# Second block: the stage of the decay and forget rates, split between the gating stage and the end of the second projection

## The chip, the cores and the metric

The kernel runs on one core of one Trainium2 chip. The metric is the device time of one execution in microseconds, the median of several runs. A core has five engines that matter here: TensorE (PE; PEld is its weight load), VectorE (DVE), ScalarE (ACT), GpSimd (POOL) and SyncE (SP), which issues most DMAs. Each runs its own instructions in order; they meet only at semaphores and at the barriers that close a block of code.

## What is computed

The reference is a model of three transformer-like blocks on 512 tokens of width 1024. The change lies in the second, `hybrid_layer`, which projects its input and feeds four branches: a gated delta rule (A), a gated convolution (B), stick-breaking attention (C) and forgetting attention (D). The rates are small per-token gates for A and D:

```python
(qA, kA, vA, zA, aA, bA, glu, zB, qC, kC, vC, zC,
 qD, kD, vD, zD, fD, gates) = jnp.split(x @ w_in, SPLIT_POINTS, axis=-1)
gA = -jnp.exp(a_log) * jax.nn.softplus(aA + dt_bias)      # 4 heads
betaA = jax.nn.sigmoid(bA)                                # 4 heads
oA = gated_delta_rule(qA, kA, vA, gA, betaA)
g_lin, g_gate = jnp.split(glu, 2, axis=-1)
hB = causal_dwconv(g_lin * jax.nn.sigmoid(g_gate), conv_dw) + conv_dw_bias   # 31 taps
hB = jax.nn.silu(layer_norm(hB, conv_ln_g, conv_ln_b))
log_f = jax.nn.log_sigmoid(fD + forget_bias)              # 8 heads
oD = forgetting_attention(qD, kD, vD, log_f)
```

Everything is float32; large products are made in three passes from a leading and a rest part of each operand.

## The kernel before

Work is cut into stages. A stage (`Core.stage`, line 113) has its own tiles and semaphores and holds one block of code per engine; the block ends with a barrier of all engines, and no instruction of the next stage starts before it. Only DMAs whose semaphores outlive a stage (`FirstUnit`, line 563) run across.

`second_projections` (line 2327) is the part around the change. It runs these stages one after the other:

- `proj2a`, a `project` call (line 611). For each section it loads weight units in turn into two slots, splits them, multiplies and evicts. Its first section evicts through Sigmoid into `wide` (line 2350), the following ones copy, and the last, `w2_rates`, copies 16 columns per token into `rate` (line 2359). SyncE's list of loads can end with a function `then`, called in its queue behind the last load (in `project`, behind the loop over sections).
- `glu`, a small stage: SyncE issues the first weight unit of the next projection (`w_z.load`), VectorE multiplies the four chunks of `wide` by `lin` (line 2373), GpSimd clears the pad (line 2378).
- `proj2b`, a `project` call over 14 weight units. ScalarE begins by masking the first unit as soon as its DMA has landed (line 741), then makes the leading parts of the input (line 748). Its evictions are Silu for eight units (line 836) and scaled copies for the last six (line 2388 is the last section's). `between=convolutions(...)` puts convolution steps into VectorE's list: for each unit `n`, `part(dve, n)` runs ahead of the split of the next unit. Units 0 to 10 carry the 31 taps of branch B (lines 2202, 2204), units 10 to 13 the four taps of branch A (line 2215). Behind unit 13 there is no split left.
- `rates` (line 1613), a stage of its own: SyncE loads 16 biases, broadcast to all partitions; VectorE adds them (lines 1645, 1647, 1649); ScalarE takes Exp of the decay parameter, Abs, Exp, and Sigmoid for `beta` (lines 1634 to 1639); VectorE then closes softplus by a series of dependent steps on 128x48 values (lines 1651 to 1662), each of which waits for the one before it, and writes `log_f` and `g`.
- `conv_ln`, a `feature_norm` call (line 271): SyncE issues the first unit of the third projection, ScalarE takes Silu of a third of `short` (`aside`, line 318), loads the Sqrt table (line 321), scales the mean (line 324); TensorE sums columns (line 347) and spreads the mean (line 354).
- `proj2c`, the third projection, behind a barrier like the rest.

`Steps` (line 135) is the helper that makes an engine wait for its own last instruction. ScalarE's function tables are loaded by `ACT_TABLE_LOAD` instructions that stand in the trace at the line of the function that needs them; the program's source does not write them, but for two preloads.

Of the kernel before, what the change touches and what calls it, by code (L numbers as in the profile page):

```python
# [12 lines left out]
ALU = mybir.AluOpType  # L13
ACT = mybir.ActivationFunctionType
AX_X = mybir.AxisListType.X

P = 128
T = 512
TT = T // P
# [1590 lines left out]
                each(dve, body, begin)  # L1610


def rates(k, raw, g, beta, log_f):

    nc = k.nc
    H, F = GDN_HEADS, 8
    W = H + F
    with k.stage("rates") as (sb, sem):  # L1620
        bias = sb("bias", [P, 2 * H + F])
        y, mag, e, s, s2, p = (sb(x, [P, TT, W]) for x in ("y", "mag", "e", "s", "s2", "p"))
        rate = sb("rate", [P, H])
        landed, biased, exped, own, other = (sem(x) for x in (
            "biases_landed", "y_ready", "exp_ready", "vector_steps", "scalar_steps"))
        with nc.Block() as block:
            @block.sync
            def _(sp):
                sp.dma_start(bias[:, :], k.dram["rate_biases"][0:1, :].broadcast_to([P, 2 * H + F])).then_inc(landed, 16)

            @block.scalar
            def _(act):
                act.wait_ge(landed, 16)
                act.activation(rate[:, :], bias[:, W:W + H], ACT.Exp).then_inc(exped, 1)
                act.wait_ge(biased, 1)
                act.activation(mag[:, :, :], y[:, :, :], ACT.Abs).then_inc(other, 1)
                act.wait_ge(other, 1)
                act.activation(e[:, :, :], mag[:, :, :], ACT.Exp, scale=-1.0).then_inc(exped, 1)
                act.activation(beta[:, :, :], raw[:, :, H:2 * H], ACT.Sigmoid).then_inc(exped, 1)

            @block.vector
            def _(dve):
                step = Steps(dve, own)
                dve.wait_ge(landed, 16)
                step.then(dve.tensor_tensor(y[:, :, 0:H], raw[:, :, 0:H],
                                            bias[:, 0:H].unsqueeze(1).broadcast_to([P, TT, H]), ALU.add))
                step.do(dve.tensor_tensor(y[:, :, H:W], raw[:, :, 2 * H:2 * H + F],
                                          bias[:, H:W].unsqueeze(1).broadcast_to([P, TT, F]), ALU.add))
                dve.tensor_scalar(y[:, :, H:W], y[:, :, H:W], -1.0, None, ALU.mult).then_inc(biased, 1)
                dve.wait_ge(exped, 3)  # L1650
                step.do(dve.tensor_scalar(s[:, :, :], e[:, :, :], 2.0, None, ALU.add))
                step.do(dve.reciprocal(s[:, :, :], s[:, :, :]))
                step.do(dve.tensor_tensor(s[:, :, :], s[:, :, :], e[:, :, :], ALU.mult))
                step.do(dve.tensor_tensor(s2[:, :, :], s[:, :, :], s[:, :, :], ALU.mult))
                step.do(dve.tensor_scalar(p[:, :, :], s2[:, :, :], 1.0 / 15, None, ALU.mult))
                for n in (13, 11, 9, 7, 5, 3):
                    step.do(dve.scalar_tensor_tensor(p[:, :, :], p[:, :, :], 1.0 / n, s2[:, :, :], ALU.add, ALU.mult))
                step.do(dve.scalar_tensor_tensor(p[:, :, :], p[:, :, :], 1.0, s[:, :, :], ALU.add, ALU.mult))
                step.do(dve.tensor_scalar(p[:, :, :], p[:, :, :], 2.0, None, ALU.mult))
                step.do(dve.scalar_tensor_tensor(p[:, :, :], y[:, :, :], 0.0, p[:, :, :], ALU.max, ALU.add))  # L1660
                step.then(dve.tensor_scalar(log_f[:, :, :], p[:, :, H:W], -1.0, None, ALU.mult))
                step.do(dve.scalar_tensor_tensor(g[:, :, :], p[:, :, 0:H], -1.0,
                                                 rate[:, :].unsqueeze(1).broadcast_to([P, TT, H]), ALU.mult, ALU.mult))


def stick_breaking(k, q, keys, v, out, log_f, minus_f, x_parts):
# [660 lines left out]
def second_projections(k, y, short, fox, q_d, k_d, v_d, q_c, k_c, v_c, g, beta, log_f, w_glu, x_high):  # L2327

    nc = k.nc
    pad = CONV_K - 1  # L2330
    acc = k.h[:, 0:4, :]
    with ExitStack() as ctx:
        def sb(what, shape):
            return ctx.enter_context(k.tensor(f"second_{what}", shape, F32))

        wide = sb("wide", [P, 4, pad + T])
        rate = sb("rates", [P, TT, 2 * GDN_HEADS + 8])
        lin = k.h[:, 4:8, :]

        def scaled(dst, scale):  # L2340
            return lambda eng, n, ps: eng.activation(at(dst, n), ps, ACT.Copy, scale=scale)

        def plain(dst):
            return scaled(dst, 1.0)

        def silu_of(first):
            return activates_to(y[:, first:first + 4, :], ACT.Silu)

        def opened(eng, n, ps):
            return eng.activation(at(wide, n)[:, pad:pad + T], ps, ACT.Sigmoid)  # L2350

        d = k.dram

        raw = [q_c, k_c, v_c]
        project(k, "proj2a", [
            Section(d["w2_glu_gate"], 1, KD, k.x, opened, "scalar"),
            Section(d["w2_glu_lin"], 1, KD, k.x, plain(lin), "scalar"),
            *[Section(d["w2_qkv_a"][n:n + 1], 1, KD, k.x, plain(raw[n]), "scalar") for n in range(3)],
            Section(d["w2_rates"], 1, KD, k.x, lambda eng, n, ps: eng.activation(rate[:, n, :], ps, ACT.Copy), "scalar",
                    width=2 * GDN_HEADS + 8, by_tokens=True),  # L2360
        ], room={"leading": [a[:, 0:8, :].rearrange("p n t -> p (n t)") for a in (short, fox)], "parts": [y[:, 0:8, :], y[:, 8:16, :]]}, first=w_glu)
        w_z = first_unit(k, "proj2b", Section(d["w2_z_a"], 2, KD, None, None, None, chunks=2))
        with k.stage("glu") as (sb2, sem):
            opened_, cleared = sem("glu_opened"), sem("pad_cleared")
            with nc.Block() as block:
                @block.sync
                def _(sp):
                    w_z.load(sp, sem)

                @block.vector  # L2370
                def _(dve):
                    for n in range(4):
                        dve.tensor_tensor(wide[:, n, pad:pad + T], wide[:, n, pad:pad + T], lin[:, n, :],
                                          ALU.mult).then_inc(opened_, 1)

                @block.gpsimd
                def _(pool):
                    pool.memset(wide[:, :, 0:pad], 0.0).then_inc(cleared, 1)

        def raw_chunk(n):  # L2380
            return raw[n // 4][:, n % 4, :]

        class Raw:
            def __getitem__(self, key):
                return raw_chunk(key[1])[:, key[2]]

        def values(dst):
            return lambda eng, n, ps: eng.activation(dst[:, n % TT, n // TT * 2 * P:(n // TT + 1) * 2 * P], ps, ACT.Copy)

        x_parts = Parts(Halves(k.over("x_leading_low", k.h[:, 4:8, :], [P, 4, T]), k.over("x_leading_high", x_high[:, :, :], [P, 4, T])),  # L2390
                        k.over("x_rest", k.x[:, :, :], [P, KD, T]))
        project(k, "proj2b", [
            Section(d["w2_z_a"], 2, KD, k.x, silu_of(0), "scalar", chunks=2),
            Section(d["w2_z_b"], 2, KD, k.x, silu_of(4), "scalar", chunks=2),
            Section(d["w2_z_c"], 2, KD, k.x, silu_of(8), "scalar", chunks=2),
            Section(d["w2_z_d"], 2, KD, k.x, silu_of(12), "scalar", chunks=2),
            Section(d["w2_q_d"], 2, KD, k.x, scaled(q_d, DH ** -0.5), "scalar", chunks=2),
            Section(d["w2_k_d"], 2, KD, k.x, plain(k_d), "scalar", chunks=2),
            Section(d["w2_v_d"], 2, KD, k.x, values(v_d), "scalar", width=2 * P, by_tokens=True),
        ], between=convolutions(k, Raw(), wide, acc, short, 14), room={"given": x_parts}, first=w_z)  # L2400
        rates(k, rate, g, beta, log_f)
        chunks = [acc[:, n, :] for n in range(4)]
        w_qc = first_unit(k, "proj2c", Section(d["w2_q_c"], 2, KD, None, None, None, chunks=2))
        feature_norm(k, "conv_ln", [(chunks, chunks, [k.p("conv_ln_g", n) for n in range(4)])], 1.0 / 512,
                     "eps_2", then=w_qc.load, shift=[k.p("conv_ln_b", n) for n in range(4)], center=True, func=ACT.Silu,
                     times=[(y[:, 4 + n, :], acc[:, n, :]) for n in range(4)], aside=[short[:, n, :] for n in range(GDN_QKV)])
# [1365 lines left out]
```

## Time and profile before

| what | value |
|---|---|
| median of 3 runs | 3543.5 us |
| the three runs | 3542.44, 3543.5, 3554.76 us |
| the profiled execution | 3547.47 us |
| its span, first to last instruction | 3545.6 us |
| mean granted TensorE clock | 0.93 of full speed |
| PE / DVE / ACT / POOL busy | 90% / 61% / 41% / 7% |
| the stretch of the change, from `glu` to `conv_ln` | about 871 to 1050 us of the span |

A share of busy time is a mean over stages with different limits, so the stretch is read by itself: first the busy time by stage, then each engine's timeline, where the bracket behind an instruction gives the idle time before it and what ended it. Timelines merge neighbouring equal instructions (x4 is four of them, with their common length). Start times are microseconds from the start of the span; lengths are microseconds too.

### The profile page before, as it was taken

The page shows a single profiled execution, that of the slowest core. Times are in us where ns is not written, and L with a number is a line of the kernel's source. Part 1 is how long each engine was busy: PE and PEld are TensorE (multiplying, and loading weights), DVE is VectorE, ACT ScalarE, POOL GpSimd, SP SyncE. Part 2 cuts the span into 40 slices and gives each one's busy share as a digit, 9 for nine tenths or more (in the row PEclk, how much of TensorE's full clock was granted, in tenths as well). Part 3 has the DMA queues.
Part 4 walks back from the last instruction along what each step waited for, and adds up shares of the span by engine and source line. Part 5 has one row for each costly group of instructions (what it writes and reads, how often), then busy time and mean ns, then how long its engine had stood idle before and what let it go on. Part 6 is the DMA issues. An engine that isn't in the chain of part 4 may idle for free. (4 is left out here: it accounts for less than half of the span.)

```text
span 3545.6 us, 47051 instructions
## 1 busy us (share of the span) xinstructions
PE 3179.3 (90%) x16596; PEld 2386.2 (67%) x16596; DVE 2165.2 (61%) x2939; ACT 1449.0 (41%) x1995; POOL 254.3 (7%) x195
## 2 busy tenths in 40 slices
PE   7888899999978978899987977968999999999996
PEld 5756787877867567788755845755667667667664
DVE  4375766333973364554455385456788878878875
ACT  1263222011232431210123144336777777777773
POOL 0000000000000000000000000001221222212211
PEclk9889999998989887899988978969999999999998
DMA  5411222232322000122255201039999999999994
GB/s 167 159 31 36 83 95 95 91 94 66 91 64 68 17 2 10 55 97 98 88 232 183 88 1 45 24 116 405 397 403 404 383 401 396 384 396 397 392 389 174
DMA packets 192379, 631.03 MB, mean 178 GB/s; under 512 B 13608, under 2 KB 114088, under 8 KB 137216
## 3 DMA queue, kind: packets, MB, share of 16 engines
q1 hardware_dynamic: 184096, 599.53, 44.7%
q0 software_dynamic: 7536, 26.48, 2.9%
q10 hardware_dynamic: 624, 3.33, 0.2%
q8 instruction: 83, 1.36, 0.2%
q14 instruction: 40, 0.33, 0.0%
HBM read 605.64 MB, written 26.27 MB: 178 GB/s over the span
## 5 line engine op out<-in xcount | busy, mean ns | idle before, releaser
L500 DVE TENSOR_TENSOR experts_rest<-experts_weights,experts_leading 128x2048 fp32r<-128x2048 f32 x322 | 736.5, 2287 | 147.8 <-ACT experts_leading L3344 143.1
L3344 ACT CAST experts_leading<-experts_weights 128x2048 fp32r<-128x2048 f32 x323 | 610.4, 1899 | 104.0 <-PE psum L508 57.6
L3201 PE MATMUL psum<-experts_leading,experts_xT_few 128*128 128x512 f32 x384 | 154.1, 401 | 6.2 <-DVE experts_xT_few L500 6.2
L506 PE MATMUL psum<-experts_leading,experts_xT_leading 128*128 128x512 f32 x384 | 152.0, 396 | 0.0
L3202 PE MATMUL psum<-experts_rest,experts_xT_few 128*128 128x512 f32 x384 | 151.8, 395 | 0.0
L507 PE MATMUL psum<-experts_rest,experts_xT_leading 128*128 128x512 f32 x384 | 151.3, 394 | 0.0
L508 PE MATMUL psum<-experts_leading,experts_xT_rest 128*128 128x512 f32 x384 | 150.2, 391 | 0.0
L506 PE MATMUL psum<-ff_up_source_leading,ff_up_leading 128*128 128x512 f32 x352 | 140.6, 399 | 10.0 <-DVE ff_up_source_rest L500 10.0
L507 PE MATMUL psum<-ff_up_source_rest,ff_up_leading 128*128 128x512 f32 x352 | 139.1, 395 | 0.0
L508 PE MATMUL psum<-ff_up_source_leading,ff_up_rest 128*128 128x512 f32 x352 | 138.6, 394 | 0.0
L3145 POOL DMA_INDIRECT expert_sums<-experts_y,experts_targets x32 | 85.4, 2670 | 716.3 <-ACT experts_y L3418 405.6
L3209 PE MATMUL psum<-experts_weights,experts_xT_few_whole 128*64 128x512 f32 x256 | 118.9, 608 | 0.0
L3296 PE MATMUL psum<-experts_weights,experts_xT_whole 128*128 128x512 f32 x256 | 116.7, 599 | 0.0
L1566 ACT ACTIVATE merge_gate<-psum,parameters 128x512 f32<-128x512 f32 x32 | 22.1, 690 | 208.2 <-PE psum L508 208.2
L506 PE MATMUL psum<-erge_gate_source_leading,merge_leading 128*128 128x512 f32 x256 | 101.3, 396 | 6.4 <-DVE merge_gate_source_rest L500 4.7
L506 PE MATMUL psum<-experts_leading,experts_hidden_leading 128*128 128x512 f32 x256 | 105.1, 410 | 0.0
L3228 PE MATMUL psum<-experts_leading,experts_hidden_leading 128*128 128x512 f32 x256 | 103.6, 405 | 0.0
L3369 ACT ACTIVATE experts_hidden_leading<-psum 128x128 fp32r<-128x128 f32 (+1 forms) x128 | 42.4, 331 | 146.7 <-PE psum L3175 145.9
L507 PE MATMUL psum<-experts_rest,experts_hidden_leading 128*128 128x512 f32 x256 | 101.5, 396 | 0.0
L508 PE MATMUL psum<-erge_gate_source_leading,merge_rest 128*128 128x512 f32 x256 | 101.3, 396 | 0.0
L507 PE MATMUL psum<-merge_gate_source_rest,merge_leading 128*128 128x512 f32 x256 | 101.3, 396 | 0.0
L3229 PE MATMUL psum<-experts_rest,experts_hidden_leading 128*128 128x512 f32 x256 | 100.9, 394 | 0.0
(846 smaller groups left out, 7725.0 us busy)
## 6 DMA issues: line engine op xcount, KB each, us to landing
experts_weights<-in_w_up SPq DMA_DIRECT2D x259, 1024.0 KB, 12.3
experts_weights<-in_w_down SPq DMA_DIRECT2D x128, 1024.0 KB, 10.8
ada_unit<-in_w_ada SPq DMA_DIRECT2D x12, 2048.0 KB, 17.4
merge_first<-in_w_merge SPq DMA_DIRECT2D x16, 768.0 KB, 4.4
merge_weights<-in_w_merge SPq DMA_DIRECT2D x16, 768.0 KB, 4.1
ff_up_first<-in_w_up SPq DMA_DIRECT2D x11, 1024.0 KB, 4.8
ff_up_weights<-in_w_up SPq DMA_DIRECT2D x11, 1024.0 KB, 4.8
down_first<-in_w_down SPq DMA_DIRECT2D x8, 704.0 KB, 4.9
```

What stands on the lines that cost most here:

```text
L500: return dve.tensor_tensor(out, src, leading.bitcast(F32), ALU.subtract)
L506: pe.matmul(out, lh, rh, start=start, stop=False)
L507: pe.matmul(out, lh, rl, start=False, stop=False)
L508: return pe.matmul(out, ll, rh, start=False, stop=stop)
L3145: pool.indirect_dma_start(out=sums, out_offset=bass.IndirectOffsetOnAxis(ap=targets[rows_of(s), s:s + 1], axis=0), in_=y[rows_of(s), :, :] ...
L3201: pe.matmul(unit_bank(0, u), few_x[:, kk, :], high[:, n, :], start=kk == 0, stop=False)
L3202: last = pe.matmul(unit_bank(0, u), few_x[:, kk, :], low[:, n, :], start=False, stop=ends)
L3209: last = pe.matmul(unit_bank(0, u)[0:FEW, :], few_whole[:, KD // 2 + n, :], w[:, n, :], start=False, stop=n == KD // 2 - 1, skip_group_che ...
L3228: pe.matmul(k.bank(2 + u), hidden.leading[:, kk, :], high[:, n, :], start=kk == 0, stop=False)
L3229: last = pe.matmul(k.bank(2 + u), hidden.leading[:, kk, :], low[:, n, :], start=False, stop=kk == KD - 1)
L3296: last = pe.matmul(unit_bank(1, 0), x_whole[:, kk, :], w[:, n, :], start=False, stop=kk == KD - 1)
L3344: act.copy(leading(s, h), weights.half(h)).then_inc(masked, 1)
```

## The change

The stage `rates` is dissolved into a class with four methods, and its tiles are allocated for the whole of `second_projections`. `load` issues the biases' DMA and waits for its landing at the end of SyncE's queue in `proj2a`. `open_vector` and `open_scalar` run in the stage `glu`: VectorE's three opening steps stand ahead of its four products, ScalarE's four functions are alone there, with Sigmoid now first. `close` holds VectorE's closing steps and runs in `proj2b` behind the last tap, at unit 13. The arithmetic of each instruction is unchanged.

```diff
-def rates(k, raw, g, beta, log_f):
...
+class Rates:
...
+    def load(self, sp, sem):
+        landed = sem("rate_biases_landed")
+        sp.dma_start(self.bias[:, :], self.k.dram["rate_biases"][0:1, :].broadcast_to([P, 2 * GDN_HEADS + 8])).then_inc(landed, 16)
+        sp.wait_ge(landed, 16)
+
+    def open_vector(self, dve, own, biased):
...
+        step.then(dve.tensor_tensor(y[:, :, 0:H], raw[:, :, 0:H], bias[:, 0:H].unsqueeze(1).broadcast_to([P, TT, H]), ALU.add))
+        step.do(dve.tensor_tensor(y[:, :, H:W], raw[:, :, 2 * H:2 * H + F], bias[:, H:W].unsqueeze(1).broadcast_to([P, TT, F]),
+                                  ALU.add))
+        dve.tensor_scalar(y[:, :, H:W], y[:, :, H:W], -1.0, None, ALU.mult).then_inc(biased, 1)
+
+    def open_scalar(self, act, biased, other):
+
+        H, F = GDN_HEADS, 8
+        act.activation(self.beta[:, :, :], self.raw[:, :, H:2 * H], ACT.Sigmoid).then_inc(other, 1)
+        act.activation(self.rate[:, :], self.bias[:, H + F:2 * H + F], ACT.Exp).then_inc(other, 1)
+        act.wait_ge(biased, 1)
+        act.activation(self.mag[:, :, :], self.y[:, :, :], ACT.Abs).then_inc(other, 1)
+        act.wait_ge(other, 3)
+        act.activation(self.e[:, :, :], self.mag[:, :, :], ACT.Exp, scale=-1.0).then_inc(other, 1)
+
+    def close(self, dve, own):
...
+        step.do(dve.tensor_scalar(s[:, :, :], e[:, :, :], 2.0, None, ALU.add))
+        step.do(dve.reciprocal(s[:, :, :], s[:, :, :]))
...
+        step.then(dve.tensor_scalar(self.log_f[:, :, :], p[:, :, H:W], -1.0, None, ALU.mult))
+        step.do(dve.scalar_tensor_tensor(self.g[:, :, :], p[:, :, 0:H], -1.0,
+                                         self.rate[:, :].unsqueeze(1).broadcast_to([P, TT, H]), ALU.mult, ALU.mult))
...
+        rates = Rates(k, sb, rate, g, beta, log_f)
...
-        ], room={"leading": [a[:, 0:8, :].rearrange("p n t -> p (n t)") for a in (short, fox)], "parts": [y[:, 0:8, :], y[:, 8:16, :]]}, first=w_glu)
+        ], room={"leading": [a[:, 0:8, :].rearrange("p n t -> p (n t)") for a in (short, fox)], "parts": [y[:, 0:8, :], y[:, 8:16, :]]}, first=w_glu, then=rates.load)
...
+                @block.scalar
+                def _(act):
+                    rates.open_scalar(act, biased, other)
...
                 def _(dve):
+                    rates.open_vector(dve, own, biased)
                     for n in range(4):
...
+        def beside(sem):
+            convolve, own = convolutions(k, Raw(), wide, acc, short, 14)(sem), sem("rate_steps")
+
+            def part(dve, n):
+                convolve(dve, n)
+                if n == 13:
+                    rates.close(dve, own)
+            return part
...
-        ], between=convolutions(k, Raw(), wide, acc, short, 14), room={"given": x_parts}, first=w_z)
-        rates(k, rate, g, beta, log_f)
+        ], between=beside, room={"given": x_parts}, first=w_z)
```

## Rows read from the trace of the kernel before

**Rows 1.** The page's first line: the span.

```profile
span 3545.6 us, 47051 instructions
```

**Rows 2.** Table by stages: busy us and instructions per engine, clock, DMA.

```profile
core 0: us, PE busy (x) PEld busy (x) DVE busy (x) ACT busy (x) POOL busy (x), PEclk, DMA share, GB/s
...
1039.90:1049.60 9.70, 0.00 (x0) 0.00 (x0) 3.82 (x19) 3.55 (x7) 0.00 (x0) 0.71 0.01 1
1049.60:1055.00 5.40, 1.97 (x36) 1.58 (x36) 0.00 (x0) 5.12 (x8) 0.29 (x1) 0.50 0.68 191
```

**Rows 3.** Timeline of ScalarE, 1039 to 1055: start, length, instruction, idle before.

```profile
1039.59 0.38 ACT L2388 ACTIVATE second_fox<-psum 128x256 f32<-128x256 f32 x1 [2.51 <-PE psum L508]
1040.25 1.28 ACT L1634 ACT_TABLE_LOAD   x1 [0.27 <-PEq L665]
1042.72 0.20 ACT L1634 ACTIVATE rates_rate<-rates_bias 128x4 f32<-128x4 f32 x1 [1.19 <-DMA rates_bias<-in_rate_biases]
...
1045.08 0.22 ACT L1639 ACTIVATE second_beta<-second_rates 128x16 f32<-128x16 f32 x1
1049.65 1.28 ACT L318 ACT_TABLE_LOAD   x1 [4.36 <-PEq L1626]
1050.95 2.19 ACT L318 ACTIVATE second_qkv<-second_qkv 128x512 f32<-128x512 f32 x4
```

**Rows 4.** Timeline of VectorE, 1032 to 1049.

```profile
1032.02 2.74 DVE L2215 SCALAR_TENSOR_TENSOR second_qkv<-second_v_stick,parameters,second_qkv 128x509 f32<-128x509 f32 x4
1042.72 0.18 DVE L1645 TENSOR_TENSOR rates_y<-second_rates,rates_bias 128x16 f32<-128x16 f32 x1 [7.96 <-DMA rates_bias<-in_rate_biases]
...
1043.03 0.18 DVE L1649 TENSOR_SCALAR rates_y<-rates_y 128x32 f32<-128x32 f32 x1
1045.32 0.19 DVE L1651 TENSOR_SCALAR rates_s<-rates_e 128x48 f32<-128x48 f32 x1 [2.11 <-ACT second_beta L1639]
...
1049.00 0.17 DVE L1662 SCALAR_TENSOR_TENSOR second_g<-rates_p,rates_rate 128x16 f32<-128x16 f32 x1
```

**Rows 5.** Timeline of SyncE's queue, 838 to 876: its DMA issues.

```profile
838.48 0.81 SPq L677 DMA_DIRECT2D proj2a_weights<-in_w_rates  x2
871.10 1.26 SPq L580 DMA_DIRECT2D proj2b_first<-in_w_z_a  x2
873.92 1.55 SPq L677 DMA_DIRECT2D proj2b_weights<-in_w_z_a  x2
```

**Rows 6.** Timelines of ScalarE, then VectorE, around the gating, 870 to 883.

```profile
870.66 0.18 ACT L2359 ACTIVATE second_rates<-psum 128x16 f32<-128x16 f32 x1 [3.23 <-PE psum L726]
875.44 1.06 ACT L741 ACTIVATE proj2b_leading<-proj2b_first 128x1024 fp32r<-128x1024 f32 x1 [4.60 <-DMA proj2b_first<-in_w_z_a]
...
881.51 1.99 ACT L760 ACTIVATE proj2b_leading<-proj2b_weights 128x1024 fp32r<-128x1024 f32 x2
...
871.15 2.50 DVE L2373 TENSOR_TENSOR second_wide<-second_wide,normed 128x512 f32<-128x512 f32 x4 [41.14 <-PEq L665]
```

**Rows 7.** Instructions of line 1566: count, ns min/median/max, first and last start.

```profile
L1566 ACT ACTIVATE ple_gate<-psum,parameters x8: 688/690/692, 1784.5 to 1832.7; 128x512 f32<-128x512 f32 x8
L1566 ACT ACT_TABLE_LOAD  x4: 1283/1283/1283, 1459.6 to 1511.0; - x4
```

**Rows 8.** Timelines of TensorE: the opening at 878, then 1049 to 1075.

```profile
878.58 0.77 PE L506 MATMUL psum<-x_leading_low,proj2b_leading 128*128 128x512 f32 x1 [7.95 <-DVE x_rest L500]
...
883.41 0.43 PE L508 MATMUL psum<-x_leading_low,proj2b_rest 128*128 128x512 f32 x1
...
1049.69 1.93 PE L347 MATMUL psum<-normed,constants 128*32 128x128 f32 x32 [10.14 <-PEq L1626]
1054.96 0.81 PE L354 MATMUL psum<-conv_ln_mean,conv_ln_first_rows 32*128 32x128 f32 x8 [3.34 <-ACT conv_ln_mean L324]
...
1070.97 0.76 PE L506 MATMUL psum<-x_leading_low,proj2c_leading 128*128 128x512 f32 x1 [8.91 <-DVE proj2c_rest L500]
...
1074.52 0.45 PE L508 MATMUL psum<-x_leading_low,proj2c_rest 128*128 128x512 f32 x1
```

More of the change, by code:

```diff
@@ L1610, in _ @@
                 each(dve, body, begin)
-def rates(k, raw, g, beta, log_f):
[L1617 to L1663, printed above, removed]
@@ new lines, with __init__ @@
+class Rates:
+    def __init__(self, k, sb, raw, g, beta, log_f):
+        self.k, self.raw, self.g, self.beta, self.log_f = k, raw, g, beta, log_f
+        H, F = GDN_HEADS, 8
+        self.bias = sb("rate_biases", [P, 2 * H + F])
+        self.y, self.mag, self.e, self.s, self.s2, self.p = (sb(f"rate_{x}", [P, TT, H + F]) for x in ("y", "mag", "e", "s", "s2", "p"))
+        self.rate = sb("rate", [P, H])
+    def load(self, sp, sem):
[3 more added lines that the diff above has]
+    def open_vector(self, dve, own, biased):
+        H, F = GDN_HEADS, 8
+        W, y, raw, bias = H + F, self.y, self.raw, self.bias
+        step = Steps(dve, own)
+        step.then(dve.tensor_tensor(y[:, :, 0:H], raw[:, :, 0:H], bias[:, 0:H].unsqueeze(1).broadcast_to([P, TT, H]), ALU.add))
[3 more added lines that the diff above has]
+    def open_scalar(self, act, biased, other):
+        H, F = GDN_HEADS, 8
+        act.activation(self.beta[:, :, :], self.raw[:, :, H:2 * H], ACT.Sigmoid).then_inc(other, 1)
[5 more added lines that the diff above has]
+    def close(self, dve, own):
+        H, F = GDN_HEADS, 8
+        W, y, e, s, s2, p = H + F, self.y, self.e, self.s, self.s2, self.p
+        step = Steps(dve, own)
+        step.do(dve.tensor_scalar(s[:, :, :], e[:, :, :], 2.0, None, ALU.add))
+        step.do(dve.reciprocal(s[:, :, :], s[:, :, :]))
+        step.do(dve.tensor_tensor(s[:, :, :], s[:, :, :], e[:, :, :], ALU.mult))
+        step.do(dve.tensor_tensor(s2[:, :, :], s[:, :, :], s[:, :, :], ALU.mult))
+        step.do(dve.tensor_scalar(p[:, :, :], s2[:, :, :], 1.0 / 15, None, ALU.mult))
+        for n in (13, 11, 9, 7, 5, 3):
+            step.do(dve.scalar_tensor_tensor(p[:, :, :], p[:, :, :], 1.0 / n, s2[:, :, :], ALU.add, ALU.mult))
+        step.do(dve.scalar_tensor_tensor(p[:, :, :], p[:, :, :], 1.0, s[:, :, :], ALU.add, ALU.mult))
+        step.do(dve.tensor_scalar(p[:, :, :], p[:, :, :], 2.0, None, ALU.mult))
+        step.do(dve.scalar_tensor_tensor(p[:, :, :], y[:, :, :], 0.0, p[:, :, :], ALU.max, ALU.add))
+        step.then(dve.tensor_scalar(self.log_f[:, :, :], p[:, :, H:W], -1.0, None, ALU.mult))
+        step.do(dve.scalar_tensor_tensor(self.g[:, :, :], p[:, :, 0:H], -1.0,
+                                         self.rate[:, :].unsqueeze(1).broadcast_to([P, TT, H]), ALU.mult, ALU.mult))
@@ L2364, in second_projections @@
             opened_, cleared = sem("glu_opened"), sem("pad_cleared")
+            own, biased, other = sem("vector_steps"), sem("y_ready"), sem("scalar_steps")
             with nc.Block() as block:
```

## The prediction

> **What bounds the kernel now.** I read the page first. The span of the profiled execution is 3545.6 us [rows 1]; the execution took 3547.47 us, so 1.9 us lie around the span. TensorE is busy for most of it, but the change touches one short stretch, so the share over the whole span decides nothing. The next view is the table by stages [rows 2]: from 1039.9 to 1049.6 TensorE does nothing at all, VectorE is busy 3.82 us and ScalarE 3.55 us, and hardly a byte moves. This is the rates stage, and it stands alone: the stages are closed by barriers, so the projection before it has ended and the normalization behind it has not begun.
>
> The timelines of the engines show the chain inside it [rows 3, 4]. The last product's eviction ends at 1039.97 (1039.59 + 0.38). At 1040.25 ScalarE begins to load a table and SyncE issues the biases, which land at 1042.72; VectorE has waited 7.96 us by then. Three small VectorE steps lead to ScalarE's Abs and Exp, ScalarE loads another table for Sigmoid, VectorE waits 2.11 us more, and a run of 16 dependent steps goes from 1045.32 to 1049.17. The normalization's first ScalarE instruction starts at 1049.65. The whole 9.40 us from 1040.25 to 1049.65 lies on the path; nothing in it is bound by throughput.
>
> Behind it the normalization is bound by ScalarE at first: a table load at 1049.65, activations from 1050.95, and TensorE waits 3.34 us for the mean that ScalarE makes after them [rows 3, 8]. TensorE's column sums began at 1049.69 and took 1.93 us, so they were done by 1051.62, well before.
>
> **What the change removes.** The stage goes, and with it its two barriers. If its work finds cover elsewhere, the normalization starts where the rates stage started: 1049.65 - 1040.25 = 9.40 us less.
>
> A table load goes too. Before, the Sigmoid for beta is the last function ahead of the normalization, so Silu's table is loaded again at 1049.65. After the change, the last table function ahead of it is the Silu of the projection, followed by copies alone. Whether a loaded table survives stage ends is seen at another place: one line takes Sigmoid for the merge gates and, two stages on with a projection of copies between, 8 times for the next gates from 1784.5; all four loads of that line lie between 1459.6 and 1511.0 [rows 7]. The table survived two stage ends, so I take the load as gone. From its start to the first activation is 1050.95 - 1049.65 = 1.30 us, and since TensorE waits for ScalarE there, all of it counts. If it stays, the term is 0.
>
> The Trainium skill, "ScalarE: Activation LUTs", section "What ACT_TABLE_LOAD costs", prices a switch at 1283 ns and a drain of about 1380 ns, 2.66 us in total. The load's length is that of the row, but the next activation follows at once; by the page the two terms would make 9.40 + 2.66 = 12.06 us and a median of 3531.4, and the load that the change puts beside the gating would also be dearer. No drain shows in the row, so the row decides.
>
> **What it moves ahead: the biases.** The DMA is put at the end of SyncE's queue in the first projection, with a wait for its landing. That queue's last issue is at 838.48 and takes 0.81 us [rows 5]; with the 2.47 us that the biases took from the stage's start to use (1040.25 to 1042.72, [rows 3]) they are there by about 841.8. Behind the waiting SyncE only the stage's end is queued, and ScalarE's last eviction there starts at 870.66 [rows 6]. Cost 0, under 28 us of cover. Without that cover it would cost at most 2.5 us.
>
> **What it moves beside the gating.** ScalarE gets Sigmoid, Exp, Abs and Exp with one table load (Sigmoid's table is still loaded from the gate's own section). The same set of work with one load ran from 1042.72 to 1045.30 (1045.08 + 0.22), so about 2.58 us [rows 3]: from 871.1 to 873.7. VectorE gets the three opening steps ahead of its four products. They took 1042.72 to 1043.21 (1043.03 + 0.18), 0.49 us [rows 4]. The products then end at 871.15 + 2.50 + 0.49 = 874.14 instead of 873.65 and remain what closes the stage [rows 6].
>
> What waits behind them? SyncE's first unit is issued at 871.10, at the head of its queue, unchanged. ScalarE's first step in the second projection waits for this unit to land and starts at 875.44 [rows 5, 6]. SyncE issued the second unit 0.27 us after the products' end, at 873.92, so stage end and entry cost 0.27 us: now 874.41, which leaves 1.03 us before 875.44. The second unit is issued 0.49 us later. The first needed 4.34 us from issue to use; by that the second is there at 873.92 + 0.49 + 1.55 + 4.34 = 880.3, before ScalarE takes it at 881.51 [rows 5, 6]. Cost 0. If that cover fails, as it would with a second table load of 1.30 us (ScalarE then ends at 875.0, the stage's end follows at 875.3), the cost is still near 0; for a stage that overruns by as much as both loads and the 0.49 us I put the upper bound at 1.3 us. A gain is excluded, since the landing is not moved.
>
> **What it moves behind the last tap.** VectorE ends its last taps at 1034.76 (1032.02 + 2.74), and no further split is queued behind them. The closing steps took 1045.32 to 1049.17, 3.85 us; placed here they end at about 1038.7, or 1.3 us before the last eviction's end at 1039.97 [rows 3, 4]. They wait for nothing but each other: ScalarE's Exp lies 160 us back. Cost 0; if every step took a third longer, it would be just uncovered, and the worst is the whole 3.85 us.
>
> **Smaller terms, bounded.** The normalization's products now follow 0.3 to 1 us after the projection instead of after 10 us of idleness. The granted clock was 0.50 from 1049.6 on, that is 1.2 GHz [rows 2]. At 2.4 GHz the spread of 0.81 us [rows 8] and the like one behind it would be halved and the tail of the square sums shortened by some 0.3 us, an estimate: 0.4 + 0.4 + 0.3 = 1.1 us less. I take 0, since the later products lie behind waits longer than themselves, and keep 1.1 us for the range. The next projection starts cold before and after, with nine us of idleness ahead of it; its slow matmuls lasted from 1070.97 to 1074.52 (3.55 us), those of the projection before from 878.58 to 883.41 (4.83 us) [rows 8]. At half speed the difference costs (4.83 - 3.55) / 2 = 0.64 us; it may fall either way.
>
> **The sum.** -9.40 - 1.30 = -10.70 us. Against the profiled execution that is 3547.5 - 10.7 = 3536.8 us. The median of the three runs shown, 3543.5, is 4.0 us below that execution; against it I get 3532.8 us. Nothing later runs by absolute time: every later transfer is issued inside a stage, so the shift is kept to the end.
>
> **Rivals.**
> - *The table is loaded again.* For it: each of four passes over one loop loaded its table anew [rows 7]; against it: the next loops did not, and no loop stands in the stretch. Gain 9.40, median 3534.1.
> - *The opening of the second projection is late.* ScalarE or VectorE overruns 875.44. For it: only 1.03 us of slack. Gain 10.7 - 1.3 = 9.4, again 3534.1.
> - *The change doesn't hide the second half.* The closing steps end behind the last eviction. For it: 1.3 us of slack in a chain of 16 steps. Gain 10.7 - 3.85 = 6.85 at worst, 3536.7.
> - *The clock stays high through the normalization.* TensorE stays awake there. Gain 10.7 + 1.1 = 11.8, median 3531.7; with the cold start of the next projection saved too (3.55 / 2 = 1.8), 3529.9. Against it: an idle gap of 8.91 us remains ahead of that projection [rows 8]. The Trainium skill, "TensorE: Matmul & The Clock Gate", section "Why this matters for your kernels", says that idle gaps between bursts of matmuls drop the clock; by that the removed gap speaks for this rival, and the trace agrees in that the clock was 0.50 behind a gap of 10.14 us.
> - *Slower: the granted clock of the later stages.* Everything behind 1040 moves against the moments at which the clock rises. Two cold starts differ by 0.64 us already [rows 8], and unchanged runs lie between 3542.44 and 3554.76. If most runs fall late, as one of three did, the price is 3554.76 - 3543.5 = 11.3 us and the time 3532.8 + 11.3 = 3544.1, slower than before by 0.6 us; it decides from 10.7 us of added cold time on, some 17 starts at the dear end.
>
> **How the numbers follow.** Forecast 0.70, table again 0.07, late opening 0.05, closing uncovered 0.06, clock high 0.06, clock later slower 0.06. The first five lie between 3529.9 and 3536.8. The low end is the high clock's 3529.9 less the 1.1 us by which the fastest run lies under the median, 3529; the high end takes in the profiled execution's 3536.8 and half the way from there to the slow run's 3544.1, so 3541. A measurement of this kernel can tell about 0.5%, 17.7 us, from no change; the gain is 0.3%. So: faster by over 0.5% 0.03 (the gain plus a favourable clock), within 0.5% 0.96, slower 0.01.
>
> **What would show it.** After the change, the normalization's first Silu follows the last eviction by 0.3 us with no table load before it; TensorE's gap there is about 0.8 us instead of 10.14; VectorE's closing chain lies between the last tap and the last eviction and ends 1 us before it; ScalarE's first step in the second projection still waits for its DMA and TensorE still starts there 7.5 us after the first unit's issue, 871.10 to 878.58. Wrong would be a VectorE step ending behind the last eviction, a start of the second projection later than 879, or a stretch behind the normalization that is longer than before at the same clock.

## The result and the profile after

| | before | after |
|---|---|---|
| median of the runs | 3543.5 us | 3527.75 us |
| lowest and highest run | 3541.36 and 3554.76 us | 3524.81 and 3533.13 us |
| ratio, 95% interval | | 0.9947 (0.9933 to 0.9962) |
| span of the profiled execution | 3545.6 us | 3525.9 us |
| mean granted clock in it | 0.930 | 0.933 |

The forecast was 3532.8 us in a range of 3529 to 3541. The time lies 1.25 us below the range: 15.75 us less between the medians, some 19 us by the ratio, where 10.7 were forecast.

ScalarE's timeline answers to [rows 3, 6]. Columns: start, length, instruction, and in brackets the idle time before it and what ended it:

```profile
875.62 0.22 ACT L1644 ACTIVATE second_beta<-second_rates 128x16 f32<-128x16 f32 x1 [0.28 <-PEq L665]
875.85 1.28 ACT L1645 ACT_TABLE_LOAD   x1
877.14 0.20 ACT L1645 ACTIVATE second_rate<-second_rate_biases 128x4 f32<-128x4 f32 x1
...
877.51 0.24 ACT L1649 ACTIVATE second_rate_e<-second_rate_mag 128x48 f32<-128x48 f32 x1
879.98 1.06 ACT L741 ACTIVATE proj2b_leading<-proj2b_first 128x1024 fp32r<-128x1024 f32 x1 [2.23 <-DMA proj2b_first<-in_w_z_a]
...
1044.32 0.38 ACT L2400 ACTIVATE second_fox<-psum 128x256 f32<-128x256 f32 x1 [2.47 <-PE psum L508]
1044.99 2.19 ACT L318 ACTIVATE second_qkv<-second_qkv 128x512 f32<-128x512 f32 x4 [0.29 <-PEq L665]
...
1048.60 0.26 ACT L324 ACTIVATE conv_ln_mean<-psum 128x128 f32<-128x128 f32 x1
```

Beside the gating, ScalarE takes Sigmoid without a load, loads one table, and is done at 877.75; it then still waits 2.23 us for its DMA. At the other end the last eviction ends at 1044.70, the normalization's Silu starts at 1044.99 with no load ahead of it, and the mean is scaled at 1048.60. From the end of the last eviction to that mean it was 1054.56 - 1039.97 = 14.59 us before; it is 1048.60 - 1044.70 = 3.90 us now: 10.69 us less, where 10.70 were forecast.

VectorE's timeline, which answers to [rows 4, 6]:

```profile
875.64 0.18 DVE L1636 TENSOR_TENSOR second_rate_y<-second_rates,second_rate_biases 128x16 f32<-128x16 f32 x1 [41.16 <-PEq L665]
...
876.04 2.49 DVE L2385 TENSOR_TENSOR second_wide<-second_wide,normed 128x512 f32<-128x512 f32 x4
...
1036.69 2.71 DVE L2220 SCALAR_TENSOR_TENSOR second_qkv<-second_v_stick,parameters,second_qkv 128x509 f32<-128x509 f32 x4
1039.44 0.19 DVE L1656 TENSOR_SCALAR second_rate_s<-second_rate_e 128x48 f32<-128x48 f32 x1
...
1043.12 0.17 DVE L1667 SCALAR_TENSOR_TENSOR second_g<-second_rate_p,second_rate 128x16 f32<-128x16 f32 x1
```

The opening steps delay the four products by 0.40 us (875.64 to 876.04). The closing steps start as soon as the last tap ends and are done at 1043.29, 1.41 us ahead of the last eviction's end.

SyncE's queue, which answers to [rows 5]:

```profile
843.16 0.81 SPq L677 DMA_DIRECT2D proj2a_weights<-in_w_rates  x2
844.01 0.43 SPq L1628 DMA_DIRECT2D second_rate_biases<-in_rate_biases  x1
875.58 1.27 SPq L580 DMA_DIRECT2D proj2b_first<-in_w_z_a  x2
```

The biases are issued right behind the last unit of the first projection, 31 us ahead of their use. TensorE, which answers to [rows 8]:

```profile
883.12 0.77 PE L506 MATMUL psum<-x_leading_low,proj2b_leading 128*128 128x512 f32 x1 [8.01 <-DVE x_rest L500]
...
1045.01 1.08 PE L347 MATMUL psum<-normed,constants 128*32 128x128 f32 x32 [0.73 <-PEq L665]
1049.00 0.81 PE L354 MATMUL psum<-conv_ln_mean,conv_ln_first_rows 32*128 32x128 f32 x8 [2.91 <-ACT conv_ln_mean L324]
```

The second projection opens 7.54 us after its first unit's issue (875.58 to 883.12; it was 7.48, 871.10 to 878.58), and its slow matmuls lasted to 888.4, 5.2 us. The gap ahead of the normalization's column sums is 0.73 us instead of 10.14, and the sums took 1.08 us instead of 1.93.

So the stretch did what was forecast, and the rest lies behind it. Two tables by stages show where. Each row runs from the first product of one stage to the first of a later one: from the second projection to the spread of the normalization's mean, from there to stick-breaking attention, to the delta rule, to its scan, to the merge, to the experts, to the end. Columns: stretch, its length, busy us and instructions of PE, PEld, DVE, ACT and POOL, granted clock, DMA share, GB/s. Before:

```profile
878.58:1054.96 176.38, 161.27 (x800) 134.12 (x801) 151.25 (x225) 56.39 (x78) 0.29 (x1) 0.95 0.28 80
1054.96:1143.20 88.24, 75.58 (x441) 62.65 (x441) 29.67 (x35) 21.94 (x37) 0.00 (x0) 0.89 0.20 61
1143.20:1291.40 148.20, 126.39 (x845) 83.95 (x845) 75.16 (x188) 74.93 (x120) 1.40 (x1) 0.90 0.05 15
1291.40:1394.58 103.18, 75.54 (x1486) 67.97 (x1486) 52.26 (x126) 18.98 (x48) 0.52 (x1) 0.83 0.01 2
1394.58:1451.00 56.42, 48.44 (x209) 41.70 (x209) 25.60 (x68) 15.75 (x52) 0.00 (x0) 0.54 0.08 29
1451.00:2389.10 938.10, 802.05 (x4263) 618.43 (x4263) 488.50 (x769) 229.46 (x393) 11.96 (x19) 0.91 0.27 95
2389.10:3545.60 1156.50, 1109.70 (x4536) 762.13 (x4536) 896.77 (x758) 814.47 (x808) 237.12 (x161) 0.98 0.97 379
```

After:

```profile
883.10:1049.00 165.90, 160.86 (x801) 133.78 (x801) 150.87 (x222) 51.60 (x72) 0.29 (x1) 0.98 0.29 83
1049.00:1137.50 88.50, 75.84 (x441) 62.87 (x441) 29.66 (x35) 21.94 (x37) 0.00 (x0) 0.89 0.21 64
1137.50:1283.40 145.90, 124.31 (x846) 82.64 (x845) 75.20 (x188) 74.91 (x120) 1.40 (x1) 0.91 0.04 15
1283.40:1383.41 100.01, 72.59 (x1485) 65.39 (x1485) 52.34 (x126) 18.95 (x48) 0.52 (x1) 0.82 0.01 2
1383.41:1429.30 45.89, 37.48 (x209) 32.10 (x209) 25.08 (x68) 15.77 (x52) 0.00 (x0) 0.72 0.11 35
1429.30:2366.80 937.50, 801.22 (x4262) 617.88 (x4263) 488.62 (x769) 229.50 (x393) 11.67 (x19) 0.91 0.27 95
2366.80:3525.90 1159.10, 1111.89 (x4536) 763.31 (x4536) 896.56 (x758) 814.06 (x808) 235.51 (x161) 0.98 0.97 378
```

The stretch of the change is 10.48 us shorter (176.38 to 165.90). Then the clock enters. The scan, with the same 209 products, lasted 56.42 us at a mean clock of 0.54 and lasts 45.89 us at 0.72: 10.53 us. The two stretches ahead of it are 2.30 and 3.17 us shorter. On the other side the program stood 4.5 us later when the second projection opened (883.1 against 878.58), in code that is nearly the same in both, and the experts took 2.6 us longer. Together: +4.5 - 10.5 + 0.3 - 2.3 - 3.2 - 10.5 - 0.6 + 2.6 = -19.7 us, the difference of the spans.

The scan is a chain: for each of eight chunks, TensorE multiplies the state, VectorE corrects, TensorE multiplies twice, VectorE updates the state. Whatever TensorE's clock costs there lies on the path. In the trace of before TensorE waits 2.44 us for the cleared state, begins the scan at the full clock of 2.4 GHz, falls to half of it, 1.2 GHz, about 1 us later, and stays there for 44 us while it is busy without a break (by the profile, which models the ends of products). The scan's first products, with the idle time before them, and two rows of the table:

```profile
1394.58 1.27 PE L2115 MATMUL psum<-delta_scan_state,delta_w_q 128*128 128x128 f32 x8 [2.44 <-POOL delta_scan_state L2094]
...
1394.58:1395.40 0.82, 0.82 (x7) 0.82 (x8) 0.08 (x1) 0.00 (x0) 0.00 (x0) 1.00 0.74 172
1396.10:1440.00 43.90, 43.90 (x182) 38.12 (x182) 17.85 (x53) 10.07 (x35) 0.00 (x0) 0.50 0.03 11
```

### The profile page after: what moved, and what is told of

The parts are those of the page before. It is cut to its first block and busy times, and to the rows that moved or that the text cites. A ratio compares the mean times of both kernels' runs of the same rounds, so it can differ in the third digit from the quotient of the medians.

```text
span 3525.9 us, 47034 instructions
## 1 busy us (share of the span) xinstructions
PE 3168.4 (90%) x16596; PEld 2375.0 (67%) x16596; DVE 2164.4 (61%) x2939; ACT 1446.0 (41%) x1993; POOL 252.4 (7%) x195
## 6 DMA issues: line engine op xcount, KB each, us to landing
experts_weights<-in_w_down SPq DMA_DIRECT2D x128, 1024.0 KB, 10.7
```

## The experiments

The theory after the result, A: the change gives its 10.7 us, and the rest is the granted clock of later stages, the scan's above all. The rival, B: the changed program gains elsewhere by something other than the clock.

**The clock of the scan held up, in both kernels.** Six products of constants run ahead of the scan, where TensorE stands idle for the stage's change; their results are overwritten.

```diff
+                for _ in range(6):
+                    pe.matmul(k.bank(6), k.c("ident"), k.const[:, 0:BANK], start=True, stop=True)
                 pe.wait_ge(cleared, 1)
                 for n in range(N):
```

> The kernel before, with six extra 128x512 products of constants ahead of the delta rule's scan, so that TensorE does not stand idle there and the scan begins at 2.4 GHz. Theory A (what lies beyond the forecast 10.7 us is the granted clock of the scan, which in the trace of before was 1.2 GHz for the whole scan): the scan runs at 2.4 GHz throughout, about 27 us instead of 47; the six products cost about 4.5 us, so some 10 to 15 us less than before, 3529 to 3534 us. Theory B (the extra gain comes from something else in the changed program, such as its code or places): nothing follows from the clock of the scan for the difference of the pair; this kernel alone may gain the same.

Measured: 3536.61 us median, against 3545.14 for the kernel before beside it. The scan, by the table by stages, and TensorE's six products ahead of it (two records for each):

```profile
1396.10:1433.60 37.50, 28.77 (x210) 24.11 (x208) 25.10 (x68) 15.77 (x52) 0.00 (x0) 0.91 0.07 22
...
1390.88 5.39 PE L2108 MATMUL psum<-constants 128*128 128x512 f32 x12 [1.72 <-PEq L1880]
```

> The changed kernel with the same six products ahead of the scan. Theory A: its scan runs at 2.4 GHz throughout too, so the difference to warm_before is the forecast 10.7 us within 1.5 us, the time about 3519 to 3524 us. Theory B: the difference to warm_before stays at the 16 to 18 us that the plain pair shows.

Measured: 3526.25 us. The scan, and the six products ahead of it:

```profile
1389.70:1427.20 37.50, 28.77 (x210) 24.10 (x208) 25.11 (x68) 15.77 (x52) 0.00 (x0) 0.91 0.07 22
...
1382.49 7.36 PE L2113 MATMUL psum<-constants 128*128 128x512 f32 x12 [1.71 <-PEq L1885]
```

With the products run straight into it, both scans last 37.50 us at 0.91. The difference of the pair is 3536.61 - 3526.25 = 10.4 us: the forecast gain, as A has it. Resampling the recorded runs puts the difference of the means at 10.5 us, between 7.6 and 13.5 in 95 of 100 draws, so B's 16 to 18 us fall; that the gain is 10.7 within 1.5 is more than these runs can tell. Both medians are some 2.5 us above A's range. For that no cause is shown: the products took 7.36 us in the changed kernel's trace, where they began at the low clock, but 5.39 us in that of before, where the granted clock was 1.00 from 1390 to 1396, against the 4.5 us of the guess.

**The moments of before, with the changed program.** 46 dependent steps on VectorE stand in for the removed stage.

```diff
+        with k.stage("pad") as (sb2, sem):
+            own, scratch = sem("pad_steps"), sb2("scratch", [P, TT, GDN_HEADS + 8])
...
+                    for _ in range(46):
+                        step.do(dve.tensor_scalar(scratch[:, :, :], rates.p[:, :, :], 2.0, None, ALU.mult))
         chunks = [acc[:, n, :] for n in range(4)]
```

> The changed kernel with a stage of 46 dependent small VectorE steps between the second projection and the normalization: it lasts 10.7 us, as long as what the change removes, so all that follows stands at the moments of before, with the changed program's code. Theory A, if the scan's clock hangs on those moments: back to the kernel before, 3542 to 3545 us. Theory B: 3527.75 + 10.7 = 3538.4 us, 5 us below before.

Measured: 3538.13 us. The scan by the table, and ScalarE's timeline at the start of the normalization (the bracket's idle time begins with the last eviction's end):

```profile
1393.30:1439.20 45.90, 37.48 (x209) 32.11 (x209) 25.12 (x68) 15.80 (x52) 0.00 (x0) 0.72 0.10 35
...
1052.30 2.19 ACT L318 ACTIVATE second_qkv<-second_qkv 128x512 f32<-128x512 f32 x4 [11.03 <-PEq L2424]
```

The pad lasts as wanted: 11.03 us from the last eviction's end to the Silu, 10.74 more than in the changed kernel. The time rises by 10.4 and no more; the scan stays at 45.9 us. (The spans of the two traces differ by 9.7 us: 10.6 more in the stretch, 3.0 more in stick-breaking attention, 3.3 less ahead of the second projection.) So A in its simple form is wrong: the moment at which the later stages begin, counted from the second projection, does not alone set their clock. The moment counted from the start of the span is not ruled out: there this scan began at 1393.30, 1.28 us ahead of that of before. The number is B's, but nothing here speaks for B's cause: the scan's clock is still 0.72 instead of 0.54.

**The table term alone.** Silu's table is loaded in the rates stage of the kernel before, beside VectorE's closing steps.

```diff
                 act.activation(beta[:, :, :], raw[:, :, H:2 * H], ACT.Sigmoid).then_inc(exped, 1)
+                act.preload_act_table(ACT.Silu)
```

> The kernel before with Silu's table loaded at the end of ScalarE's list in the rates stage, beside VectorE's closing steps: the table term alone. Forecast: no table load at the head of the normalization, 1.3 us less from the last eviction to the mean, 3542.2 us if the clock later falls the same way. If the table were loaded again all the same: no change in that stretch, 3543.5 us.

Measured: 3544.05 us against 3545.14; the ratio 1.0 (0.9991 to 1.0009) can't tell 1.3 us. ScalarE's timeline tells it:

```profile
1043.01 0.38 ACT L2389 ACTIVATE second_fox<-psum 128x256 f32<-128x256 f32 x1 [2.51 <-PE psum L508]
...
1048.81 1.28 ACT L1640 ACT_TABLE_LOAD   x1
1053.16 2.19 ACT L318 ACTIVATE second_qkv<-second_qkv 128x512 f32<-128x512 f32 x4 [3.07 <-PEq L1626]
...
1056.77 0.26 ACT L324 ACTIVATE conv_ln_mean<-psum 128x128 f32<-128x128 f32 x1
```

The loads stand beside VectorE's steps, the normalization begins with Silu itself, and from the last eviction's end (1043.39) to the mean it is 13.38 us instead of 14.59: 1.21 less, the table term.

**The half beside the gating alone.** The closing steps get a stage of their own behind the projection.

```diff
                 convolve(dve, n)
-                if n == 13:
-                    rates.close(dve, own)
...
+        with k.stage("close") as (sb2, sem):
...
+                    rates.close(dve, own)
```

> The changed kernel with the closing steps not behind the last tap but in a stage of their own between the projection and the normalization: the half beside the gating alone. Forecast: 3.85 us of steps and about 0.5 us of stage lie on the path again, so 4.4 us more than the changed kernel from the last eviction to the normalization, 3532 us if the clock behind it falls as in the changed kernel; the opening of the second projection as in the changed kernel. If the half behind the tap were worth nothing: 3527.75 us.

Measured: 3537.37 us. The scan by the table, then ScalarE's timeline behind the new stage:

```profile
1388.50:1440.30 51.80, 43.62 (x208) 37.47 (x208) 25.29 (x68) 15.70 (x52) 0.00 (x0) 0.60 0.09 30
...
1047.17 2.19 ACT L318 ACTIVATE second_qkv<-second_qkv 128x512 f32<-128x512 f32 x4 [4.65 <-PEq L2422]
```

From the last eviction's end to the Silu it is 4.65 us instead of 0.29: 4.36 more, as forecast for this half. But the time rose by 9.6 us; the scan is longer by 5.9 (51.80 against 45.89), at 0.60.

**The cover of the closing steps.** They run twice behind the last tap.

```diff
                 if n == 13:
                     rates.close(dve, own)
+                    rates.close(dve, again)
```

> The changed kernel with the closing steps run twice behind the last tap: the cover by itself. In the changed kernel they end at 1043.29 and the last eviction at 1044.70, 1.4 us later. Forecast: the second run takes 3.85 us more, ends 2.4 us behind the eviction, and the normalization starts 2.4 to 2.6 us later, 3530.3 us. If the steps stretched beside the products: later than that.

Measured: 3535.39 us. The scan by the table, ScalarE at the normalization's start (the last eviction ended at 1044.14), and VectorE's last step of the first and of the second set:

```profile
1386.30:1436.50 50.20, 41.94 (x209) 36.18 (x209) 25.32 (x68) 15.75 (x52) 0.00 (x0) 0.65 0.09 32
...
1045.60 2.19 ACT L318 ACTIVATE second_qkv<-second_qkv 128x512 f32<-128x512 f32 x4 [1.46 <-PEq L665]
...
1041.02 0.17 DVE L1667 SCALAR_TENSOR_TENSOR second_g<-second_rate_p,second_rate 128x16 f32<-128x16 f32 x1
...
1044.90 0.17 DVE L1667 SCALAR_TENSOR_TENSOR second_g<-second_rate_p,second_rate 128x16 f32<-128x16 f32 x1
```

The second set takes 3.88 us (1041.19 to 1045.07), and the normalization starts 1.46 us after the last eviction's end instead of 0.29. That is 1.17 us and not the 2.4 forecast, because in this execution VectorE was done with the first set 2.95 us ahead of the last eviction (1041.19 against 1044.14) instead of 1.41. The cover is there, and it is between 1.4 and 3 us wide. The time, however, rose by 7.6 us, and again the scan is longer, by 4.3 us. The projection itself was slower too: from its first product to the last eviction's end it took 163.70 us instead of 161.58, and TensorE's clock was 0.52 from 1010 to 1012, where it stood at 1.00 in the changed kernel's trace.

**The same with the clock of the scan held up.**

Both edits shown above together: the six products and the doubled closing steps.

> The changed kernel with the closing steps twice and the six products ahead of the scan. The closing steps alone moved the normalization by 1.2 us, but the time rose from 3528 to 3535.4 us. Theory A (the 6 us beyond those 1.2 are the granted clock of the delta rule's scan): with the clock held up there, 1.2 us over warm_after's 3526.25, 3527.5 us, within 1.5. Rival C (the second set of steps costs time elsewhere): 3532 us or more.

Measured: 3528.05 us, 1.8 us over the kernel with the six products alone. The scan by the table, and ScalarE at the normalization's start:

```profile
1394.00:1431.50 37.50, 28.77 (x210) 24.10 (x208) 25.08 (x68) 15.75 (x52) 0.00 (x0) 0.91 0.07 22
...
1047.92 2.19 ACT L318 ACTIVATE second_qkv<-second_qkv 128x512 f32<-128x512 f32 x4 [2.98 <-PEq L665]
```

By the medians, the 6 us that the second set seemed to cost are gone with the scan's cold clock. That speaks against C, but the five runs lie between 3525.20 and 3536.03 us and do not exclude it. The normalization starts 2.98 us after the last eviction instead of 0.29, 2.69 more: in this execution the second set costs what was forecast for it, 2.4 to 2.6 us.

**Second traces of both kernels.** The scan by the table, first of the kernel before, then of the changed one.

> The kernel before, for a second trace of it. Open: does the clock of the delta rule's scan differ from one execution to the next of one kernel, or does each kernel have its own? If it is drawn anew in each execution, the scan lasts 46 us in some traces of this kernel and 56 in others; if it belongs to the kernel, 56 us again.

Measured: 3543.9 us in one execution.

```profile
1397.60:1448.70 51.10, 42.90 (x208) 37.06 (x209) 25.29 (x68) 15.73 (x52) 0.00 (x0) 0.63 0.09 32
```

> The changed kernel, for a second trace of it. If the scan's clock is drawn anew in each execution, 46 us or 56 us; if it belongs to the kernel, 46 us again.

Measured: 3528.07 us in one execution.

```profile
1383.40:1429.20 45.80, 37.43 (x208) 32.01 (x208) 25.04 (x68) 15.71 (x52) 0.00 (x0) 0.72 0.10 35
```

The kernel before had 56.4 us in one trace and 51.1 in the other: its scan's clock differs from one execution to the next. The changed kernel had 45.9 and 45.8: the same twice. Neither plain form of the question holds. The spans of this second pair differ by 15.9 us, close to the difference of the medians: 12.3 us lie in the stretch of the change, 5.2 in the scan, and the other stretches lose 1.6 together. So the scan's part of the gain is not the same in every execution, and the stretch, 178.21 us in this trace of before, varies by itself.

In all eight traces without extra products, the scan's length follows from how long its clock stays low. Read in steps of a quarter us, the clock rises 20 us after the scan's start in the changed kernel, its second trace and the padded kernel (45.9 us); 32 to 34 us after it in the kernel with the steps doubled (50.2), the second trace of before (51.1) and the kernel with the closing stage (51.8); 45 us after it in the first trace of before (56.4), and 46 in the kernel before with Silu's table loaded early (57.3). Each is longer than 37.5 us by 0.40 to 0.43 of that time.

**A cheaper way to hold the clock up.** Two products behind the last ones of the stage ahead of the scan, three ahead of the scan.

```diff
                         after(t)
                         after(t + 1)
+                    for _ in range(2):
+                        pe.matmul(k.bank(1), k.c("ident"), k.const[:, 0:BANK], start=True, stop=True)
...
+                for _ in range(3):
+                    pe.matmul(k.bank(6), k.c("ident"), k.const[:, 0:BANK], start=True, stop=True)
                 pe.wait_ge(cleared, 1)
```

> The changed kernel with the extra products cut to five and placed earlier: two behind the last products of the stage ahead of the scan, where TensorE stands idle until the stage ends, three ahead of the scan. Six products held TensorE from 1382.49 to 1389.85, 7.4 us, most of it before the clock rose. Theory A: if the clock is up when the scan begins, the scan again lasts about 31 us less its head, and the time is 2 to 4 us below warm_after, 3522 to 3524 us. If five are too few, the scan begins at 1.2 GHz as in the changed kernel and the products are lost: 3530 us.

Measured: 3522.24 us, ratio to before 0.9941 (0.9927 to 0.9954). The scan, then TensorE ahead of it (the two, the three):

```profile
1382.80:1420.30 37.50, 28.78 (x210) 24.11 (x208) 25.13 (x68) 15.80 (x52) 0.00 (x0) 0.91 0.08 28
...
1376.67 3.15 PE L1989 MATMUL psum<-constants 128*128 128x512 f32 x4
1380.12 2.81 PE L2115 MATMUL psum<-constants 128*128 128x512 f32 x6 [0.30 <-PEq L1885]
```

The scan again lasts 37.5 us, and the extra products take 6.0 us instead of 7.4, about half of it in the stage before. By the medians this kernel is below both kernels of the study, 5.5 us under the changed one; its interval overlaps that of the changed kernel.

## Why the prediction was wrong

**What held.** The removed stage was worth 9.4 us and the table 1.3, by the chain itself: 10.69 us less from the last eviction to the mean, and 10.4 us in the pair with the clock held up. The table survives the stage end, as [rows 7] had it: Silu's was loaded at 888.06 and served at 1044.99. The biases, the opening steps and the closing steps cost nothing, as forecast: ScalarE still waits 2.23 us for its DMA, and VectorE ends 1.41 us ahead of the last eviction. The start of the second projection behind 879, which the prediction named as a sign against it, did come, at 883.12; but the first unit's issue is as late by itself (875.58 against 871.10), so the sign was ill chosen (the kernel before opened at 882.58 itself in its second trace), and the 7.54 us from the one to the other is what bears on the step. The Trainium skill's price for a table switch, 2.66 us ("ScalarE: Activation LUTs", "What ACT_TABLE_LOAD costs"), is not seen here: the activation behind the load that now stands beside the gating starts at 877.14, 1.29 us after the load began.

**The step that failed** is the one under smaller terms, that the clock behind the stretch is worth 0.64 us either way for a cold start, and with it the low end of the range. It took the length of two cold starts, 3.55 and 4.83 us, for the size of what the clock can do. There is a stage in which the clock stays low far longer: the scan's products ran for 44 us at 1.2 GHz in the trace of before, and the same stage lasts 37.5 us when TensorE works into it at 2.4. In place of 0.64 us the scan alone gave 10.5 us in the first pair of traces and 5.2 in the second. So the premise that the shift is kept to the end, as nothing later runs by absolute time, does not hold either: what follows is not the same length in each execution. The spread between the runs, 3542 to 3555 us, was the sign of it; the prediction priced it at 11.3 us on the slow side, as the rival of the later clock, and at 1.1 us on the fast one; the same mechanism can give as well as take. The mean clock of 0.54 in the row of the scan was there to be read before: a stage whose chain runs through TensorE, at half the clock, is worth up to 19 us (56.4 - 37.5) to any edit that changes how it falls.

**The rivals.** The table was not loaded again, the opening was not late, the closing was covered. The clock did not stay high through the normalization: only the column sums ran fast (1.08 us instead of 1.93), off the path; the spread of the mean took 0.81 us as before, and the gain in the stretch stayed at 10.5. The later clock moved, and to the fast side.

**What is shown and what stays open.** Shown: the extra gain goes with TensorE's granted clock in the scan, and it vanishes between the two kernels when the scan's clock is held up in both. Smaller differences in other stages, up to some 4 us either way from trace to trace, were not followed. Not shown: why the changed kernel falls to the better case. It is no matter of the moment alone, counted from the second projection, since the padded kernel keeps 45.9 us, and small edits at the same place lose it (50.2 us with the steps doubled, 51.8 with a stage of their own, one trace each). The kernel before differs from one execution to the next. How the program's stages lie against the clock's changes may decide it, but no run here sets that by itself.

## What to carry to other kernels

Before an edit of a few microseconds is forecast, look in the table by stages for a stage with a low granted clock and a chain through TensorE: how its clock falls can outweigh the edit, in either direction, and belongs on both sides of the range. To measure the edit itself, hold that stage's clock up in both kernels and compare the pair. A stage of small dependent steps can be split at the point where it waits, and each part laid where its engine is idle: both halves cost nothing here, and the function table that the stage displaced came as a further gain.

## What the runs showed that was not expected

TensorE can be busy without a break and stay at 1.2 GHz: in the trace of before it was busy for 43.90 us of 43.90 with the scan's products at a clock of 0.50. To begin the scan at 2.4 GHz is not enough to keep that clock: in the same trace it was 1.00 for the first 0.82 us, behind an idle time of 2.44 us, and then fell. Where extra products ran straight into the scan, the same chain kept it: 37.50 us at 0.91 in the four kernels with extra products, with a clock of 1.00 until the chain's end. What TensorE does around the entry, where it stands idle for a stage's change, is enough to settle it: five products of constants there took 5.96 us (3.15 + 2.81) and the scan was 8.4 us shorter than in the changed kernel (45.89 - 37.50).

A second thing: stages that are the same in two kernels differ by several us between two traces. The second projection opened 4.5 us later in the changed kernel's trace than in that of before, though only the biases' load and 0.4 us of opening steps are new ahead of it. The kernel before itself opened it at 878.58 us in one trace and at 882.58 in the other, so this is a difference between executions and need not come from the change; what makes it was not followed.
